# Dilated attention with its tokens ordered by residue and one softmax over three groups, and the last layer's memory keys and values computed beside it

## The chip, the cores and the metric

The kernel runs on one core of one Trainium2 chip. The time is what the device takes for one launch, in microseconds; a median over runs is compared. The engines are TensorE (PE), VectorE (DVE), ScalarE (ACT), GpSimd (POOL) and SyncE (SP), which here only issues DMAs.

## What is computed

Four layers over 256 tokens of width 1024, in float32. Layer one is causal differential attention, layer two dilated attention, each with a squared-ReLU MLP. The last two layers (l = 0, 1) mix by convolution, retention and spatial gating, attend across to a memory of 256 tokens, and have a gated MLP. The change is about layer two and the memory:

```python
DIL_GROUPS = ((128, 1), (512, 4), (2048, 16))
# 16 heads of 64, and 3 groups with own q, k, v; query t of a group attends t - j*dilation, j = 0..window/dilation
for g, (window, dilation) in enumerate(DIL_GROUPS):
    o_g, lse_g = dilated_group_attention(q[:, :, g], k_sh[:, :, g], v_sh[:, :, g], window, dilation)
...
wts = jax.nn.softmax(jnp.stack(lses, axis=0), axis=0)
o = jnp.sum(wts[..., None] * jnp.stack(outs, axis=0), axis=0)
...
mm = rmsnorm(mem, norm_mem[l])          # cross attention of layer l
k = (mm @ wk).reshape(B, M, XA_HEADS, XA_HEAD_DIM)
v = (mm @ wv).reshape(B, M, XA_HEADS, XA_HEAD_DIM)
```

q and k are normed per head and rotated. The weighting of the groups by their log-denominators equals one softmax over the scores of all three.

## The kernel before

**Weights.** All weights go through 280 tiles of 1 MB, in one fixed order (the list `tiles`). SP loads tile m into one of three buffers `raw` once tile m-3 is split (L357). ACT rounds it to `whi` (L894), DVE subtracts to get `wlo` (L1402), two tiles ahead of use: the helper `tick` does that once for each tile, at a place in each engine's program that is written by hand. TensorE then makes three products for each (hi hi, hi lo, lo hi): in `tile` 24 matmuls of 512 columns for a weight tile (L415 to L417), in `up_chunk` 48 of 256 columns, with the weights stationary and the result transposed (L636 to L638). Two tiles make a chunk of 512 output columns.

**Order.** Each engine runs its own program; semaphores named by events (`mark`, `at`) join them. Work other than tiles is put between or inside tiles by hand. PSUM has 8 banks: two for chunks (ACC), two for transposes (TB, taken in turn, each free when its reader has copied it), two for scores (SC), two for outputs (OB).

**Stages.** First attention layer (24 tiles, of which 8 are the memory keys and values of l = 0, sent out to DRAM and fetched back in l = 0), MLP (32), dilated layer (40), MLP (32), l = 0 (72), l = 1 (80, of which 8 are its own memory keys and values, made between its gates and its branch outputs, from the memory loaded and normed anew and with the keys transposed afterwards).

**The dilated layer before.** Six units, (half of the heads) x (group), of 6 tiles each: q, k, v. A chunk of q or k is evacuated by ACT with the row's scale (L959), squared (L1046), summed per head by DVE (L1470), scaled to 1/sqrt by POOL (L2071, L2072) and rotated by POOL (`rotate`, L2030 to L2037, once for each of 2 token tiles). TensorE transposes it (L385, 16 for q and k together). Attention of a unit goes beside the tiles of the next: for each of 4 pairs of heads `scores` (64-row matmuls L481, a mask added by a bf16 matmul L485; 128 keys for the first token tile, 256 for the second, whatever the dilation), `maxes` (L1482, L1484), `exps` (L974), `turn_p` (6 transposes), copies out (L929, L1539), `av` (6 products of 64 columns, L510 to L512). The three groups' outputs are weighted by `group_max`, `group_shares`, `group_outputs`, then transposed for the output projection. The last unit has no tiles to go beside: `drain_unit`.

**The start.** Constants, both token tiles of x (1 MB), then weight tiles; 16 transposes of x; the first tile is split whole.

## Time and profile before

| what | value |
|---|---|
| median of 3 runs | 1845.0 us (1843.95 to 1847.5) |
| the profiled execution: span | 1847.5 us |
| the profiled execution: its time | 1849.29 us |
| TensorE busy | 1779.7 us (96%) |
| VectorE busy | 1058.4 us (57%) |
| ScalarE busy | 923.2 us (50%) |
| GpSimd busy | 326.5 us (18%) |
| mean granted TensorE clock | 0.989 |
| moved by DMA | 306.84 MB, mean 166 GB/s |

Matmuls are pipelined, so a matmul's own duration overlaps its neighbours': what one costs is read from the distance between starts. An fp32 product of two unsplit operands shows as two matmul records. A few per cent of matmul records can be missing.

### The profile page before, as it was taken

How to read it: one execution, taken by the hardware profiler on the slowest of the kernel's cores; microseconds unless marked ns; L12 is line 12 of the kernel's file. 1: busy time of each engine (PE TensorE's matmuls, PEld its weight loads, DVE VectorE, ACT ScalarE, POOL GpSimd, SP SyncE). 2: the span in 40 equal slices, each digit the busy share in tenths (PEclk: the TensorE clock that was granted, in tenths of full speed). 3: DMA queues.
4: the chain of work that ended last, by engine and by line, in shares of the span. 5: the costliest groups of instructions: out<-in, count | busy, mean ns of one | idle time of the engine just before them, and what ended most of it. 6: DMA issues, size and time to landing. Idle time of an engine off the chain costs nothing.

```text
span 1847.5 us, 23177 instructions
## 1 busy us (share of the span) xinstructions
PE 1779.7 (96%) x9362; PEld 1500.6 (81%) x9362; DVE 1058.4 (57%) x1283; ACT 923.2 (50%) x1198; POOL 326.5 (18%) x245
## 2 busy tenths in 40 slices
PE   7899999998999999999999999999999999999997
PEld 6687999876787778999888887888888887878886
DVE  5567655563445456555547773655556747556554
ACT  6465544464565554444545455544455554554442
POOL 2820000046669661000120000000021000000000
PEclk9999999998999999999999999999999999999999
DMA  7435555552344323555654643555664454535551
GB/s 281 137 114 193 176 192 192 183 181 87 121 136 137 115 92 117 191 194 184 198 189 160 228 170 102 182 184 190 195 210 165 159 184 169 171 122 187 193 192 70
DMA packets 159322, 306.84 MB, mean 166 GB/s; under 512 B 5531, under 2 KB 53024, under 8 KB 158704
## 3 DMA queue, kind: packets, MB, share of 16 engines
q1 hardware_dynamic: 157792, 298.21, 48.6%
q0 software_dynamic: 1424, 7.14, 1.1%
q8 instruction: 75, 1.23, 0.3%
...
## 4 chain that ended last, share of the span: by engine, by line
PE 80%; POOL 7%; DVE 6%; ACT 4%; issue 2%; DMA 0%; SPq 0%; DVEq 0%; POOLq 0%; ACTq 0%
PE ps L415 21%; PE ps L417 20%; PE ps L416 20%; PE ps L385 4%; PE ps L636 4%; PE ps L638 4%; PE ps L637 4%; DVE wlo L1402 3%; ACT whi L894 2%; POOL work L2036 1%; POOL work L2030 1%; ACT work L974 1%; POOL rqk L2072 1%; POOL work L2037 1%; POOL work L2031 1%
## 5 line engine op out<-in xcount | busy, mean ns | idle before, releaser
L1402 DVE TENSOR_TENSOR wlo<-raw,whi 128x2048 fp32r<-128x2048 f32 x280 | 653.1, 2336 | 540.2 <-ACT whi L894 540.0
L415 PE MATMUL ps<-whi,hT_hi 128*128 128x512 f32 x1968 | 781.9, 397 | 7.2 <-DVE wlo L1402 2.0
L417 PE MATMUL ps<-whi,hT_lo 128*128 128x512 f32 x1968 | 767.3, 390 | 0.0
L416 PE MATMUL ps<-wlo,hT_hi 128*128 128x512 f32 x1968 | 766.2, 389 | 0.0
L894 ACT ACTIVATE whi<-raw 128x2048 fp32r<-128x2048 f32 x280 | 535.8, 1914 | 376.8 <-PE ps L417 325.0
L415 PEld LDWEIGHTS ps<-whi,hT_hi 128*128 128x128 f32 x1968 | 372.4, 189 | 87.1 <-issue 9.2
L417 PEld LDWEIGHTS ps<-whi,hT_lo 128*128 128x128 f32 x1968 | 371.4, 189 | 78.5
L416 PEld LDWEIGHTS ps<-wlo,hT_hi 128*128 128x128 f32 x1968 | 372.6, 189 | 71.3
L636 PE MATMUL ps<-hT_hi,whi 128*128 128x256 f32 x576 | 164.0, 285 | 0.1
L637 PE MATMUL ps<-hT_lo,whi 128*128 128x256 f32 x576 | 163.1, 283 | 0.0
L638 PE MATMUL ps<-hT_hi,wlo 128*128 128x256 f32 x576 | 163.1, 283 | 0.0
L385 PE MATMUL ps<-ident,work 128*128 128x128 f32 (+1 forms) x530 | 79.5, 284 | 39.3 <-POOL work L2037 21.7
L636 PEld LDWEIGHTS ps<-hT_hi,whi 128*128 128x128 f32 x576 | 110.7, 192 | 1.1 <-issue 0.5
L637 PEld LDWEIGHTS ps<-hT_lo,whi 128*128 128x128 f32 x576 | 110.7, 192 | 0.5
L638 PEld LDWEIGHTS ps<-hT_hi,wlo 128*128 128x128 f32 x576 | 110.6, 192 | 0.0
L385 PEld LDWEIGHTS ps<-ident,work 128*128 128x128 f32 (+1 forms) x530 | 64.6, 146 | 55.2 <-POOL work L2037 23.5
L959 ACT ACTIVATE work<-ps,rst 128x512 f32<-128x512 f32 (+1 forms) x88 | 59.8, 681 | 85.9 <-PE ps L417 80.3
L974 ACT ACTIVATE work<-ps,work 128x256 f32<-128x256 f32 (+1 forms) x128 | 52.2, 421 | 79.1 <-DVE work L1484 79.1
L929 ACT ACTIVATE work<-ps 128x512 f32<-128x512 f32 (+1 forms) x92 | 50.3, 563 | 72.9 <-PE ps L385 72.9
L1418 DVE SCALAR_TENSOR_TENSOR hT_lo<-ps,gT,hT_hi 128x256 fp32r<-128x256 f32 x120 | 49.7, 476 | 56.4 <-ACT hT_hi L909 56.4
L909 ACT ACTIVATE hT_hi<-ps,gT 128x256 fp32r<-128x256 f32 x120 | 47.4, 478 | 41.8 <-PE ps L385 41.8
L906 ACT ACTIVATE hT_hi<-ps 128x512 fp32r<-128x512 f32 x44 | 25.5, 598 | 77.0 <-PE ps L385 77.0
...
## 6 DMA issues: line engine op xcount, KB each, us to landing
...
```

Of the source, the lines that this page charges most:

```text
L385: ins = pe.transpose(ps[0:s.shape[1], TB + u % 2, j * P:j * P + n], s, ident[0:n, 0:n])
L415: pe.matmul(acc, xh, wh, start=start and k == 0, stop=False)
L416: pe.matmul(acc, xh, wl, start=False, stop=False)
L417: ins = pe.matmul(acc, xl, wh, start=False, stop=stop and k == kc - 1)
L636: pe.matmul(acc, wh, xh, start=k0 == k == nb % 2 == 0, stop=False)
L637: pe.matmul(acc, wh, xl, start=False, stop=False)
L638: ins = pe.matmul(acc, wl, xh, start=False, stop=k0 == 4 and k == 3 and nb % 2 == 1)
L894: sc.activation(whi[:, m % SPLIT, :], raw[:, m % RAW, :], CP).then_inc(*mark("hi_ready", ("hi", m)))
L929: sc.activation(dst, b, CP).then_inc(*mark("turned_a", ("T free", u)))
L959: ins = sc.activation(dst(t), ps[:, ACC + t, 0:n], fn, scale=scale)
L974: ins = sc.activation(prob(i, p, h)[:, a0:b0], ps[:, score_banks(i, p) + h, a0:b0], ACT.Exp, scale=SCALE, bias=mst[:, t, g, hh + h:hh + h ...
L1402: vec.tensor_tensor(wlo[:, m % SPLIT, :], raw[:, m % RAW, :], whi[:, m % SPLIT, :], ALU.subtract).then_inc(*mark("lo_ready", ("lo", m)))
```

## The change

What it does:

- Token order. In the dilated layer the 256 tokens stand at places p so that token tile t holds the tokens with residue 2t and 2t+1 modulo 4. The order is made as x's transposes are copied out of PSUM (ACT and DVE write with a stride of 64 elements), undone as the output is copied out. The row scales are permuted by 8 small matmuls (`split_scales`), the rotary table has a second copy in the new order.
- Keys. Groups with dilation 4 and 16 need only the keys of the query's own tile. A step is (pair of heads, token tile): 256 + 128 + 128 scores for each head in one bank, one mask, one maximum, one exponential, one sum over the three groups; the division is made on the probabilities (DVE), and no group weights are left. 16 steps take the place of 24.
- Products. `b_av` takes v as the stationary operand, 64 columns, and accumulates all three groups into one bank, the two heads in partitions 0 to 63 and 64 to 127; the result is already transposed, so the 16 transposes of the output go. A pair of heads has 16 products of 128 columns.
- Places. Steps, products and transposes have fixed hooks, two for each tile (in the middle and at the end). Steps of half 0 run at hooks 39 to 46, of half 1 at 71 to 78; the rotated q and k are transposed at the hooks of B_TURNS.
- 1/sqrt of the head sums moves from POOL (one pow) to DVE (12 small operations, `rsqrt`).
- Memory of l = 1. Its 8 tiles move from l = 1 to the end of the dilated layer, keys by `up_chunk`, values after them, beside half 1's steps; the memory is fetched once more (1 MB) and scaled by DVE, results go to DRAM and back as those of l = 0. l = 1's mixing then has the form of l = 0's: its 16 transposes of keys go.
- Start. x is loaded by column halves, the second one behind the first weight tile; the first weight tile is loaded and split in halves; 19 transposes of the identity that nothing reads (`warm`) are put ahead of the first tile.

```diff
...
+        B_ORDER = ([("q", 0), ("k", 0), ("v", 0), ("q", 1), ("k", 1), ("v", 1), ("q", 2), ("k", 2), ("v", 2)],
+                   [("q", 0), ("k", 0), ("q", 1), ("k", 1), ("v", 0), ("q", 2), ("k", 2), ("v", 1), ("v", 2)])
...
-        for u in units[2:]:
-            for w, c in unit_weights(u): chunk_tiles(w, c)
-        for c in (0, 512): chunk_tiles(a["b_w_o"][0], c)
+        MB = len(tiles)
+        for half in range(2):
+            for kind, g in B_ORDER[half]:
+                chunk_tiles(*unit_weights(("b", g, half))["qkv".index(kind)])
+        mem_tiles(1)
+        halves_tiles(a["b_w_o"][0])
...
-            if l:
-                mem_tiles(l)
...
         turned_at = {}
+        B_PRODUCTS, B_MEM, B_OUT = 36, 44, 48
+        B_STEPS = (39, 71)
+        B_TURNS = {13: (0, 0, 0), 18: (0, 0, 1), 23: (0, 1, 0), 28: (0, 1, 1), 33: (0, 2, 0), 38: (0, 2, 1),
+                   46: (1, 0, 0), 49: (1, 0, 1), 54: (1, 1, 0), 58: (1, 1, 1), 65: (1, 2, 0), 70: (1, 2, 1)}
+        B_MEM_TURNS = {61: 0, 63: 1}
+        last_turn = {}
...
+        def b_steps(hook):
+            half = int(hook >= B_STEPS[1])
+            i = hook - B_STEPS[half]
+            return half, i if 0 <= i < 8 else None, (i - 4) // 2 if i in (4, 6, 8, 10) else None, i - 2 if 2 <= i < 10 else None
+        def by_position(ap):
+            return ap.rearrange("p (r a) -> p a r", r=4)
+        def by_token(ap):
+            return ap.rearrange("p (a r) -> p a r", r=4)
...
                 if m >= RAW:
                     sp.wait_ge(*at("lo", m - RAW))
                 view = raw[:, slot, :].rearrange("p (k n) -> p k n", k=kc)
+                if m < 2:
+                    for t in range(T):
+                        last = sp.dma_start(x[:, t, m * 512:(m + 1) * 512], a["x"][0, t * P:(t + 1) * P, m * 512:(m + 1) * 512])
+                        last.then_inc(*mark(f"x_loaded{m}", ("xload", m) if t == T - 1 else None, 16))
+                if m == 0:
+                    src = srcs[0][0]
+                    sp.dma_start(view[:, 0:2], src[:, 0:2]).then_inc(*mark("first_half_landed", ("landed half",), 16))
+                    sp.dma_start(view[:, 2:4], src[:, 2:4]).then_inc(*mark(f"tile_landed{slot}", ("landed", 0), 16))
+                    continue
                 for n, (src, c0, w) in enumerate(srcs):
...
+                if m == MB + 29:
+                    sp.wait_ge(*at("b av", 0, 3))
+                    sp.dma_start(mem2, a["mem_2"][0].rearrange("(t p) d -> p t d", p=P)).then_inc(
+                        *mark("mem_loaded", ("mem 2",), 16))
...
+            def warm(n):
+                for _ in range(n):
+                    pe.transpose(ps[:, OB, 0:P], ident[:], ident[:])
...
+            def b_scores(half, i):
+                p, t = divmod(i, 2)
+                bank = SC + 2 * (i % 2)
+                if i >= 2:
+                    pe.wait_ge(*at("b exp", half, i - 2))
+                elif half:
+                    pe.wait_ge(*at("b exp", 0, 6 + i))
+                else:
+                    pe.wait_ge(*at("x", 2, T - 1, 1))
+                if i % 4 == 0:
+                    for g in range(G3):
+                        for s in range(2):
+                            pe.wait_ge(*at("T free", bt[half, g, s] + p // 2))
+                mine = slice(t * P, (t + 1) * P)
+                for g, keys, col in ((0, slice(0, S), slice(0, S)), (1, mine, slice(S, S + P)), (2, mine, slice(S + P, S + 2 * P))):
+                    for h in range(2):
+                        r = slice(64 * h, 64 * h + 64)
+                        pe.matmul(ps[:, bank + h, col], b_qkT[g][0][r, p, mine], b_qkT[g][1][r, p, keys], start=g == 0, stop=False)
+                for h in range(2):
+                    ins = pe.matmul(ps[:, bank + h, :], identb[:], maskb[:, 384 + 512 * t:896 + 512 * t], start=False, stop=True)
+                ins.then_inc(*mark("scored", ("b scores", half, i)))
...
+            def b_turn_p(half, i):
+                pe.wait_ge(*at("b prob", half, i))
+                bu[half, i] = turned_at["b p", half, i] = c.tu
+                for h in range(2):
+                    transposes([b_pr[i % 2][:, h, j * P:(j + 1) * P] for j in range(4)])
+            def b_av(half, p):
+                for i in (2 * p, 2 * p + 1):
+                    for h in range(2):
+                        pe.wait_ge(*at("T free", bu[half, i] + h))
+                if p == 0:
+                    for g in range(G3):
+                        pe.wait_ge(*at("b v", half, g, T - 1))
+                u = c.tu
+                pe.wait_ge(*at("T free", u - 2))
+                for t in range(T):
+                    for j, (g, kb) in enumerate(((0, 0), (0, 1), (1, t), (2, t))):
+                        for h in range(2):
+                            d = p * P + 64 * h
+                            ins = pe.matmul(ps[64 * h:64 * h + 64, TB + u % 2, t * P:(t + 1) * P], b_v[g][:, kb, d:d + 64],
+                                            b_pT[t][:, h, j * P:(j + 1) * P], start=j == 0, stop=j == 3)
+                ins.then_inc(*mark("transposed", ("T", u)))
+                same[("b av", half, p)] = ("T", u)
+                turned_at["b o", half, p] = u
+                c.tu += 1
+            def b_hook(hook):
+                half, step, p, turned = b_steps(hook)
+                if step is not None:
+                    b_scores(half, step)
+                if p is not None:
+                    b_av(half, p)
+                if turned is not None:
+                    b_turn_p(half, turned)
+                if hook in B_TURNS:
+                    b_turn(*B_TURNS[hook])
+                if hook in B_MEM_TURNS:
+                    n = B_MEM_TURNS[hook]
+                    turned_at["mem 2", n] = c.tu
+                    turn(mem2[:, :, n * 512:(n + 1) * 512], 4, lambda g: [("mem scaled 2",)])
+            def split_scales():
+                pe.wait_ge(*at("rs", 2))
+                u = turned_at["scales"] = c.tu
+                pe.wait_ge(*at("T free", u - 2))
+                pick = ident[:].rearrange("p (a r) -> p r a", r=4)
+                for t in range(T):
+                    for e in range(2):
+                        for b in range(T):
+                            q0 = 64 * e + 32 * b
+                            ins = pe.matmul(ps[q0:q0 + 32, TB + u % 2, t:t + 1], pick[:, 2 * t + e], rst[:, b:b + 1], start=True, stop=True)
+                ins.then_inc(*mark("transposed", ("T", u)))
+                c.tu += 1
...
             transposes([grows[0:N2, 1, :]])
+            warm(7)
             pe.wait_ge(*at("gains"))
             x_half(0, 0)
+            warm(8)
             x_half(0, 1)
+            warm(4)
...
+            for n in range(B_PRODUCTS):
+                ch = c.ch
+                half, kind, g = b_chunk(n)
+                free = (lambda t, half_: ("acc free", ch - 1, t)) if n % 2 == 0 else None
+                def in_tile():
+                    if n == 0:
+                        x_half(2, 1)
+                    if n == 1:
+                        turn_kv(0)
+                    b_hook(2 * n)
+                tile(hT[0] if kind == "q" else hT[1], 4 * (n % 2), ACCB, n % 2 == 0, n % 2 == 1,
+                     tx[2] if n < 2 else tkv[0] if n < 4 else None, free, (lambda: turn_kv(1)) if n == 1 else None, in_tile)
+                c.ch += n % 2
+                if n == 1:
+                    split_scales()
+                b_hook(2 * n + 1)
+            for n in range(B_PRODUCTS, B_PRODUCTS + 4, 2):
+                up_chunk(turned_at["mem 2", 0] if n == B_PRODUCTS else None, None, lambda n_: b_hook(2 * n_ + 1), n, lambda n_: b_hook(2 * n_))
+            for n in range(B_PRODUCTS + 4, B_MEM):
+                ch = c.ch
+                free = (lambda t, half_: ("acc free", ch - 1, t)) if n % 2 == 0 else None
+                tile(hT[0], 4 * (n % 2), ACCB, n % 2 == 0, n % 2 == 1, None, free, None, lambda: b_hook(2 * n))
+                c.ch += n % 2
+                b_hook(2 * n + 1)
+            ch = c.ch
+            pe.wait_ge(*at("b o split"))
+            tile(hT[1], 0, ACCB, True, False, None, lambda t, half_: ("acc free", ch - 1, t))
+            for i in (6, 7):
+                pe.wait_ge(*at("b exp", 1, i))
+            tile(hT[1], 0, SCB, True, False)
+            for p in range(4):
+                pe.wait_ge(*at("T free", turned_at["b o", 1, p]))
+            tile(hT[1], 4, ACCB, False, True)
+            c.ch += 1
...
+            def b_exps(half, i):
+                act.wait_ge(*at("b negmax", half, i))
+                if i >= 2 or half:
+                    act.wait_ge(*at("T", turned_at["b p", half, i - 2] + 1 if i >= 2 else turned_at["b p", 0, 6 + i] + 1))
+                for h in range(2):
+                    ins = sc.activation(b_pr[i % 2][:, h, :], ps[:, SC + 2 * (i % 2) + h, :], ACT.Exp, scale=SCALE,
+                                        bias=b_neg[:, i % 2, h:h + 1], accum_out=b_den[:, i % 2, h:h + 1])
+                ins.then_inc(*mark("exps", ("b exp", half, i)))
+            def b_out(half, p):
+                u = c.tu = turned_at["b o", half, p]
+                act.wait_ge(*at("T", u))
+                src = by_position(ps[:, TB + u % 2, 0:S])
+                if half:
+                    sc.activation(by_token(hT[1][0][:, 4 + p, :]), src, CP).then_inc(*mark("hi_turned", ("T hi", u)))
+                else:
+                    sc.activation(by_token(b_o[:, p, :]), src, CP).then_inc(*mark("turned_a", ("T free", u)))
...
+                    u = turned_at["scales"]
+                    act.wait_ge(*at("T", u))
+                    sc.activation(rsp[:], ps[:, TB + u % 2, 0:T], CP).then_inc(*mark("turned_a", ("T free", u)))
+                if n % 2 and n < B_MEM:
+                    b_products(n)
+                b_hook(2 * n + 1)
+                if n == B_PRODUCTS + 1:
+                    act.wait_ge(*at("acc", MB + B_PRODUCTS - 1, T - 1, 0))
+                    for p in range(4):
+                        act.wait_ge(*at("T free", turned_at["b o", 0, p]))
...
             def heads_rms(i, s):
                 for t in range(T):
                     dve.wait_ge(*at("sq", i, s, t))
-                if i or s:
-                    dve.wait_ge(*(at("mean sq", i, 0) if s else at("mean sq", i - 1, 1)))
+                if s and i < NA:
+                    dve.wait_ge(*at("mean sq", i, 0))
+                elif 0 < i <= NA and s == 0:
+                    dve.wait_ge(*at("mean sq", i - 1, 1))
                 settle(dve, vec.tensor_reduce(st[:, 24:40].rearrange("p (t h) -> p t h", t=T),
                                               sq.rearrange("p t (h d) -> p t h d", d=64), X, ALU.add),
                        "squares_read", "sq read", i, s)
+                if i >= NA:
+                    dve.wait_ge(*at("rope", i - 1, s, T - 1))
+                    rsqrt(rqk[:, s].rearrange("p t h -> p (t h)"), st[:, 24:40], 16, 1.0 / 64, "rqk", i, s)
...
+            def b_maxes(half, i):
+                bank = SC + 2 * (i % 2)
+                dve.wait_ge(*at("b scores", half, i))
+                settle(dve, vec.tensor_reduce(b_max[:, i % 2], ps[:, bank:bank + 2, :], X, ALU.max), "maxes", "b max", half, i)
+                vec.tensor_scalar(b_neg[:, i % 2], b_max[:, i % 2], -SCALE, None, ALU.mult).then_inc(
+                    *mark("negmaxes", ("b negmax", half, i)))
+            def b_shares(half, i):
+                dve.wait_ge(*at("b exp", half, i))
+                settle(dve, vec.reciprocal(b_rec[:, i % 2], b_den[:, i % 2]), "a_steps", "b rec", half, i)
+                for h in range(2):
+                    ins = vec.tensor_scalar(b_pr[i % 2][:, h, :], b_pr[i % 2][:, h, :], b_rec[:, i % 2, h:h + 1], None, ALU.mult)
+                ins.then_inc(*mark("a_ready", ("b prob", half, i)))
...
+    place = [4 * (p % 64) + 2 * t + p // 64 for t in range(T)]
+    for t in range(T):
+        for (window, r), keys in zip(((128, 1), (512, 4), (2048, 16)), (np.concatenate(place), place[t], place[t])):
+            d = place[t][:, None] - keys[None, :]
+            mask.append(np.where((d >= 0) & (d % r == 0) & (d // r <= window // r), 0.0, MASKED))
...
```

## Rows read from the trace of the kernel before

**Rows 1.** The profile's page: the span, and its chain by engine.
```profile
span 1847.5 us, 23177 instructions
...
PE 80%; POOL 7%; DVE 6%; ACT 4%; issue 2%; DMA 0%; SPq 0%; DVEq 0%; POOLq 0%; ACTq 0%
```

**Rows 2.** The view by stretches, four stages: busy us (count) by engine, clock, DMA, GB/s.
```profile
375.90:725.70 349.80, 326.08 (x1776) 264.20 (x1777) 180.92 (x212) 189.87 (x376) 225.87 (x160) 0.97 0.38 121
725.70:905.90 180.20, 180.19 (x1164) 165.22 (x1165) 99.71 (x84) 83.57 (x74) 0.00 (x0) 1.00 0.56 187
907.70:1079.60 171.90, 170.50 (x827) 142.20 (x826) 115.21 (x153) 86.72 (x84) 16.96 (x16) 1.00 0.56 190
1349.50:1569.20 219.70, 218.07 (x1051) 181.44 (x1050) 138.63 (x181) 114.55 (x116) 15.39 (x13) 1.00 0.54 180
```

**Rows 3.** TensorE in order of time, dilated stage and second MLP: start us, us, line.
```profile
513.46 0.33 PE L510 MATMUL ps<-work 128*128 128x64 f32 x2
...
514.83 0.93 PE L481 MATMUL ps<-work 64*128 64x128 f32 x8
515.69 0.50 PE L485 MATMUL ps<-maskb,identb 128*128 128x384 bf16 x2
515.89 0.53 PE L415 MATMUL ps<-whi,hT_hi 128*128 128x512 f32 x1
516.25 0.39 PE L416 MATMUL ps<-wlo,hT_hi 128*128 128x512 f32 x1
516.48 0.39 PE L417 MATMUL ps<-whi,hT_lo 128*128 128x512 f32 x1
...
760.57 0.28 PE L636 MATMUL ps<-hT_hi,whi 128*128 128x256 f32 x1
...
761.88 0.28 PE L638 MATMUL ps<-hT_hi,wlo 128*128 128x256 f32 x1
```

**Rows 4.** VectorE in order of time: the same step of two successive units.
```profile
516.23 1.02 DVE L1482 TENSOR_REDUCE mx<-ps 128x2 f32<-128x256 f32 x2 [0.24 <-PE ps L485]
...
564.91 1.02 DVE L1482 TENSOR_REDUCE mx<-ps 128x2 f32<-128x256 f32 x2 [0.24 <-PE ps L485]
```

**Rows 5.** TensorE in order of time: transposes that waited, in brackets for what.
```profile
414.49 1.27 PE L385 MATMUL ps<-ident,work 128*128 128x128 f32 x8 [2.40 <-POOL work L2037]
...
430.21 1.97 PE L385 MATMUL ps<-ident,work 128*128 128x128 f32 x8 [8.91 <-POOL work L2037]
...
631.04 1.33 PE L385 MATMUL ps<-ident,work 128*128 128x128 f32 x5 [3.56 <-POOL work L2037]
```

**Rows 6.** The view by stretches: the 7.8 us behind the longest wait.
```profile
430.20:438.00 7.80, 7.79 (x27) 6.57 (x28) 1.15 (x1) 3.11 (x3) 0.00 (x0) 0.64 0.00 0
```

**Rows 7.** GpSimd in order of time: one chunk's rotation, its first and last operation.
```profile
616.62 1.30 POOL L2030 TENSOR_TENSOR work<-work 128x512 f32<-128x512 f32 x1
...
629.94 1.04 POOL L2037 TENSOR_TENSOR work<-work,rqk 128x512 f32<-128x512 f32 x1
```

**Rows 8.** Groups by line and shape: busy us, mean ns of one, idle before.
```profile
L1470 DVE TENSOR_REDUCE st<-work 128x16 f32<-128x1024 f32 x12 | 14.5, 1212 | 2.9 <-ACT work L1046 2.9
L1769 DVE TENSOR_SCALAR wide<-wide,rst 128x1024 f32<-128x1024 f32 x2 | 1.4, 751 | 0.0
L1443 DVE SCALAR_TENSOR_TENSOR nw<-nw 128x8 f32<-128x8 f32 x6 | 1.0, 167 | 0.2
L974 ACT ACTIVATE work<-ps,work 128x256 f32<-128x256 f32 x48 | 22.3, 478 | 0.0
L2072 POOL TENSOR_TENSOR rqk<-rqk,power 128x16 f32<-128x16 f32 x12 | 34.9, 2907 | 1.0
```

**Rows 9.** TensorE in order of time: the end of the start, first products.
```profile
16.42 0.79 PE L415 MATMUL ps<-whi,hT_hi 128*128 128x512 f32 x1 [2.05 <-DVE wlo L1402]
...
19.15 0.48 PE L415 MATMUL ps<-whi,hT_hi 128*128 128x512 f32 x1
```

**Rows 10.** VectorE in order of time: splitting the third weight tile.
```profile
24.42 4.50 DVE L1402 TENSOR_TENSOR wlo<-raw,whi 128x2048 fp32r<-128x2048 f32 x2
```

715 lines of the change are left out of this document (243 added, 472 removed).

## The prediction

> **What bounds the kernel now.** I read the page first: the chain that ended last is 80% TensorE, and no other engine has more than 7% of it [rows 1]. So TensorE's own work and what it waits for set the time; work taken from another engine pays only where TensorE waits for it. Then the view by stretches, cut at the stages that change [rows 2]. The MLP between them is what TensorE does undisturbed: 180.2 us, all of it busy, at full clock. The dilated stage (40 tiles) takes 349.8 us, busy 326.1, clock 0.97. l = 0 and l = 1 differ, up to the end of their mixing, only by the memory's 8 tiles and what belongs to them: 171.9 against 219.7 us.
>
> Third, the timeline for the price of each piece, from start to start [rows 3]. A product of 512 columns is 0.23 us apart (516.25 to 516.48), which I take as 0.229: a tile of 24 is 5.49 us. One of 256 columns: 11 distances in 1.31 us, 0.119 each, so a tile of 48 is 5.7 us. The MLP agrees: 180.2 us less 16 x 5.7 and 16 transposes of x leaves 5.4 for each of its 16 other tiles. In the dilated stage a pair of heads has 6 products with the values in 1.37 us (513.46 to 514.83, 12 records, 0.114 each), scores in 0.86 us, and the mask in about 0.33 (0.20 to the next start, and that one's successor comes 0.13 late). Fourth, one whole unit: the same step of two successive units is 48.68 us apart [rows 4]. Less 6 x 5.49 for tiles and 1.8 for 16 transposes (0.11 each) this leaves 13.9, or 3.48 for a pair of heads; the pieces give 1.37 + 0.86 + 0.33 + 6 x 0.11 = 3.22, so 0.26 is switching and small waits.
>
> Undisturbed, the stage would take 40 x 5.49 + 24 x 3.48 + 144 transposes x 0.11 = 219.6 + 83.5 + 15.8 = 318.9 us. It takes 349.8: 30.9 us are waits and low clock. The largest are waits for GpSimd's rotation, 8.91, 3.56 and 2.40 us [rows 5]; behind the first TensorE does 7.8 us at a granted clock of 0.64, that is mostly at the lower of its two levels, 1.2 instead of 2.4 GHz, having idled for 8.9 us [rows 6]. Such stretches cost 0.03 x 349.8 = 10 us at most over the stage. The rest lies in the drain.
>
> **The change, part by part.**
>
> *Tiles in the dilated stage.* 44 x 5.49 + 4 x 5.75 = 264.6 us for 48 tiles.
>
> *Steps.* Scores go by columns: 0.86 x 512/384 = 1.15 us (by records, 12 instead of 8, it would be 1.29); mask 0.33 x 512/384 = 0.44; 8 transposes 0.90; switching 0.2. 2.7 x 16 = 43.1 us.
>
> *Products with values.* No row shows a stationary operand of 64 columns whose result goes to half of the partitions. Upper bound: it costs what a full one does, 32 records x 0.114 = 3.65 us for a pair of heads. Lower bound: the heads run side by side, 1.8. The nearest row is the scores, where the two heads use half of the rows each: 2 x 128 and 2 x 256 columns, 8 records that at 0.107 (128 columns) and 0.213 (256 columns: half a 512-column time) would take 1.28 one behind the other and take 0.86, a factor of 0.67. I take 0.8 of the upper bound, since halves of the columns are not halves of the rows: 3.0, x 8 = 24 us, with 14.6 and 29.2 as ends.
>
> *Other.* Transposes of q and k 96, of x 32 and of memory 16: 15.8 us. Row scales: 1.5 us (16 records at just under 0.1). Together 264.6 + 43.1 + 24 + 15.8 + 1.5 = 349.0 us.
>
> *Waits that stay or come.* (a) The scales stand between the first chunk and its evacuation: 0.7 for that evacuation and 0.5 for the copy of the scales with its handovers (a 512-column copy by ACT, estimated from its 256-column row [rows 8]), 1.2 us; behind it queue the squares, and all rotations. (b) GpSimd loses the pow, 2.9 us for each of 12, and DVE gains 12 operations at 0.167 plus gaps, about 2.4 us [rows 8]. The rotation of a chunk takes 14.4 us [rows 7]. From a chunk's end to the end of its rotation I count 3.2 (evacuation, squares) + 1.2 (sum) + 2.4 + 14.4 = 21.2. Most transposes come 4 or more tiles later and wait for nothing: the 8.9 and 2.4 us go. Two are close: q of the third group, half 0, at hook 33, three tiles and one pair of transposes behind its chunk (17.4 us: waits 3.8), and half 1's at hook 65 (three tiles and the memory's transposes, 19: waits 2.2). With them up to 3 us of low clock, since the one like them before had it too. (c) The two banks of transposes now hold the values' result as well: the second bank of the same step's transposes waits for its copy, 0.2 to 0.8 us beyond the 0.5 of the first four transposes, 8 times: 3 us. (d) The softmax's pace: a hook costs TensorE half a tile, a step and half a pair of products, 2.75 + 2.7 + 1.5 = 6.9 us. DVE has in it half a split (1.2 to 1.5), a maximum over 1024 (1.21 and 0.2), the reciprocal and two scalings of 512 (0.2 + 0.85, half of the 0.751 row each), the wait for ACT between them (two exponentials, 0.7 each as 256 take 0.478, and their sums: 2.0), in half 0 also a quarter of two head sums with 1/sqrt (0.9) [rows 8]: 6.4 to 6.9. That is even with TensorE, so I count 2 us. Sum of the waits 1.2 + 6 + 3 + 3 + 2 = 15.2. Without this cover, with DVE at 8 us, each of 16 steps would cost a microsecond more.
>
> Stage after: 349.0 + 15.2 = 364.2 us, against 349.8: **+14.4 us** for 8 tiles (44.6 us) more. Strided copies at the stage's ends (16 and 8 of 256 columns) I price like a plain one, 0.48; at double they would add some 2 us where TensorE waits for the first of them. That is above in the range. Masks and the output's transposes are hidden or gone; storing the keys and values by POOL has four tiles (22 us) until the MLP wants their buffers, fetching the memory (1 MB) three tiles in a stretch where DMA is 0.38 busy: nothing.
>
> *l = 1.* It becomes l = 0 in form: 171.9 instead of 219.7, **-47.8 us**. The fetch of its keys and values stands where that of l = 0 does, 12 tiles (66 us) ahead of its first use: nothing.
>
> *Start.* The first product is at 16.42 us, and the next five starts are 0.43 apart or more, the half clock, until 19.15 [rows 9]. It waits for the split of a whole tile, which comes behind x, at 2 MB. By halves each of the split's two steps is half as long (DVE's 2.25 for a whole one [rows 10]), so the split is no longer last. The second half of x is: it now ends the first 2 MB, some 4.3 us (ACT's and DVE's parts of a split) ahead of 16.42, and 8 transposes of 1 to 2 us follow: first product at about 13.5. The third tile's split is then late: it started at 24.42 [rows 10], behind DVE's tables and 1/sqrt, which wait for constants that land no sooner. So I count 3.0 us, not the 4 of arrival and clock (ends 1 and 4): **-3 us**, and the wait for the first rotation moves with it.
>
> Sum: 14.4 - 47.8 - 3.0 = -36.4 us. 1847.5 - 36.4 = 1811.1 for the span of a profile like this; the profiled execution's own time is 1849.29, the median 1845.0, so 1845.0 - 36.4 = 1808.6, **1809 us**.
>
> **Rivals.**
>
> 1. *The two heads' products overlap.* By the scores' rows half arrays do run side by side. Then the values cost 14.6 instead of 24 us: 1799. Against it: each product loads its own weights and the loads may not overlap.
> The Trainium skill ("TensorEngine Tiling (Array Packing)", Theoretical Speedup) says that a small stationary dimension of up to 64 can give up to two times by column tiling, which is what the lower end above amounts to; no run here shows it.
> 2. *DVE and ACT set the pace beside half 0,* and rotations come later still, since DVE's part of them queues behind steps and both share a slower stretch. A step's price then grows by 1 us (16 us less the 2 counted), waits for rotation by 3: 1826.
> 3. *Slower than before.* Every step's softmax is exposed: scores of step i wait for the exponential of i-2, the transposes of i for its scaling, two hooks or 13.8 us later. A chain is about 0.9 + 1.4 + 2 + 1.1, and up to 9 us where ACT first copies the previous step's transposes. From 13.8 us on each microsecond is one of TensorE's; a loss needs 36.4 + 3.7 over 16 steps, 2.5 us each, so hooks of 9.4 us: 1849. The slack of 5 us speaks against it.
> 4. *The move of the memory's tiles gains nothing,* as they cost in the dilated stage what they cost in l = 1 (47.8), and there is no gain but in attention: that is inside the sum, as the stage's non-tile work falls from 130.2 to 99.6.
>
> **How the numbers follow.** Forecast 0.56 (1803 to 1816 with its own unknowns), rival 1 0.14, rival 2 0.22, rival 3 0.05, something that leaves it within 0.2% (3.7 us, what a measurement of this kernel can tell from no change) 0.03. 1796 to 1828 holds the first three cases but for their edges. Faster 0.92, same 0.03, slower 0.05.
>
> **What would show it.** l = 1's mixing within 1 us of l = 0's (172). The dilated stage 355 to 370 us from its first product to the MLP's. Starts of the values' products near 0.09 apart (0.057: rival 1; 0.114: the upper end). In half 0 the stretch of hooks 39 to 46 at 6.9 us a hook; near 8 with DVE over 90% busy is rival 2. Waits of TensorE for POOL of some 4 and 2 us, none of 8.9. First product at 13.5 us. I would be wrong if TensorE waits for DVE's splits or scaling at most steps, or if strided copies cost several times the plain ones.

## The result and the profile after

The changed kernel takes 1840.75 us (median of 7, 1838.17 to 1841.78) against 1845.02 us (median of 7, 1843.95 to 1848.69): ratio 0.9968, 95% interval 0.9958 to 0.9979. It is 4.3 us faster, not 36, and outside the range. The two profiled executions are a little further apart, with spans of 1839.7 and 1847.5 us; the accounts below are of these 7.8 us.

First the view by stretches of the changed kernel: the dilated stage, the MLP behind it, the mixing of l = 0 and of l = 1 from first to last residual; then l = 1's in the kernel before, cut in the same way (columns as in [rows 2]).

```profile
374.10:765.90 391.80, 350.72 (x2006) 287.90 (x2017) 252.50 (x351) 190.93 (x258) 187.81 (x124) 0.97 0.41 138
766.00:946.00 180.00, 180.00 (x1165) 165.03 (x1164) 97.79 (x84) 83.50 (x74) 0.00 (x0) 1.00 0.55 187
942.20:1119.80 177.60, 176.07 (x854) 146.56 (x854) 118.63 (x158) 89.52 (x89) 16.89 (x16) 1.00 0.54 189
1383.95:1561.60 177.65, 176.13 (x854) 146.56 (x853) 118.46 (x159) 88.98 (x89) 15.79 (x14) 1.00 0.54 184
```

```profile
1343.86:1569.23 225.37, 223.62 (x1078) 185.83 (x1077) 141.65 (x186) 116.97 (x121) 15.39 (x13) 1.00 0.53 178
```

l = 1 has given back 225.37 - 177.65 = 47.7 us; 47.8 was forecast. The dilated stage went from 349.8 [rows 2] to 391.8 us: +42.0 where +14.4 was forecast. The start gave about 2.4 (v's first residual at 183.8 instead of 186.2 us). 42.0 - 47.7 - 2.4 = -8.1 us, and the spans differ by 7.8. So nearly all that is missing is missing in one stage.

TensorE's waits in that stage, by what ended them (us in total, times, longest), the six largest groups:

```profile
PE ps L417 <- POOL work L2008: 15.1, 4, 5.7
PE ps L617 <- DVE work L1584: 7.4, 4, 4.0
PE ps L417 <- DVE hT_lo L1449: 3.1, 4, 1.3
PE ps L417 <- DVE work L1584: 3.1, 3, 1.6
PE ps L417 <- DVE work L1767: 2.5, 1, 2.5
PE ps L591 <- ACT work L1043: 2.3, 1, 2.3
```

L2008 is the rotation's last operation (L2037 in [rows 5]), L1584 VectorE's copy of turned probabilities. TensorE is idle for 391.8 - 350.7 = 41.1 us; before it was 23.7 [rows 2].

GpSimd in order of time, the first operation of the first six rotated chunks of the stage and, in brackets, what GpSimd waited for before it:

```profile
397.16 3.18 POOL L2001 TENSOR_TENSOR work<-work 128x512 f32<-128x512 f32 x1 [229.42 <-DVE rqk L1476]
...
412.65 3.19 POOL L2001 TENSOR_TENSOR work<-work 128x512 f32<-128x512 f32 x1 [1.04 <-DVE rqk L1476]
...
433.44 3.19 POOL L2001 TENSOR_TENSOR work<-work 128x512 f32<-128x512 f32 x1 [2.29 <-DVE rqk L1476]
...
448.75 3.19 POOL L2001 TENSOR_TENSOR work<-work 128x512 f32<-128x512 f32 x1 [0.83 <-DVE rqk L1476]
...
469.32 3.18 POOL L2001 TENSOR_TENSOR work<-work 128x512 f32<-128x512 f32 x1 [2.09 <-DVE rqk L1476]
...
485.71 3.21 POOL L2001 TENSOR_TENSOR work<-work 128x512 f32<-128x512 f32 x1 [2.09 <-DVE rqk L1476]
```

From the start of a query's rotation to the end of its key's GpSimd takes 34.0, 33.8 and 34.7 us (ends at 431.14, 467.23 and 504.03). TensorE brings such a pair every 6 tiles and 16 transposes, 6 x 5.5 + 1.8 = 34.8 us; before, the four softmax steps lay in between and a unit took 48.7 us [rows 4]. So GpSimd is almost never free, but it does not fall behind from pair to pair: ahead of the second and the third query chunk it waits 2.3 and 2.1 us for 1/sqrt (`rqk`), whose sum had waited for ScalarE's squares. What costs is within the pair: the key chunk comes two tiles behind the query chunk, its 1/sqrt runs beside the query's rotation, and its own rotation beside VectorE's splits.

VectorE in order of time shows what that does to 1/sqrt. It is shown for the first chunk (GpSimd idle) and, from L1503 at 405.01 on, for the second (GpSimd rotating):

```profile
394.50 0.17 DVE L1468 TENSOR_SCALAR nw<-st 128x16 f32<-128x16 f32 x1
394.71 0.18 DVE L1469 TENSOR_SCALAR nw<-nw 128x16 int32<-128x16 int32 x1
...
396.80 0.18 DVE L1476 SCALAR_TENSOR_TENSOR rqk<-nw 128x16 f32<-128x16 f32 x1
...
405.01 1.22 DVE L1503 TENSOR_REDUCE st<-work 128x16 f32<-128x1024 f32 x1 [2.53 <-ACT work L1096]
406.27 0.17 DVE L1468 TENSOR_SCALAR nw<-st 128x16 f32<-128x16 f32 x1
406.48 1.21 DVE L1469 TENSOR_SCALAR nw<-nw 128x16 int32<-128x16 int32 x1
...
409.33 1.16 DVE L1476 SCALAR_TENSOR_TENSOR nw<-nw 128x16 f32<-128x16 f32 x1
...
412.30 0.17 DVE L1476 SCALAR_TENSOR_TENSOR rqk<-nw 128x16 f32<-128x16 f32 x1
```

The same twelve operations on 16 elements take 2.5 us alone and 6.2 us beside a rotation. It works the other way too: L2001 above takes 3.18 us at 397.16, where VectorE is subtracting split tiles, and 1.30 in [rows 7], where VectorE is idle. In half 0 a query chunk's rotation lasts 14.3 to 14.5 us and a key chunk's 18.3 to 18.5, against 14.4 in [rows 7].

The chain of one key chunk, the one with the longest wait (third group, half 0, hook 38), from the views in order of time of four engines: the chunk's second half is copied out, its squares are summed, GpSimd ends the query's rotation, VectorE ends 1/sqrt, GpSimd ends the key's rotation (its first operation is the 485.71 above), TensorE transposes.

```profile
478.20 0.69 ACT L1019 ACTIVATE work<-ps,rsp 128x512 f32<-128x512 f32 x1 [1.97 <-PE ps L456]
...
480.04 1.22 DVE L1503 TENSOR_REDUCE st<-work 128x16 f32<-128x1024 f32 x1 [2.62 <-ACT work L1096]
481.29 1.22 DVE L1468 TENSOR_SCALAR nw<-st 128x16 f32<-128x16 f32 x1
...
482.55 1.06 POOL L2008 TENSOR_TENSOR work<-work,rqk 128x512 f32<-128x512 f32 x1
...
485.36 0.18 DVE L1476 SCALAR_TENSOR_TENSOR rqk<-nw 128x16 f32<-128x16 f32 x1
...
502.99 1.04 POOL L2008 TENSOR_TENSOR work<-work,rqk 128x512 f32<-128x512 f32 x1
...
504.08 1.97 PE L417 MATMUL ps<-ident,work 128*128 128x128 f32 x8 [5.70 <-POOL work L2008]
```

GpSimd was free at 483.61, but 1/sqrt was ready only at 485.54. TensorE stood at the transposes from 498.38 on, 20.2 us after the copy at 478.20; the chain took 25.8.

The dilated products with the values, by their starts:

```profile
538.77 0.88 PE L617 MATMUL ps<-work 128*64 128x128 f32 x12 [2.26 <-DVE work L1584]
539.45 0.42 PE L617 MATMUL ps<-work,nat 128*64 128x128 f32 x4
539.66 0.85 PE L617 MATMUL ps<-work 128*64 128x128 f32 x12
540.32 0.42 PE L617 MATMUL ps<-work,nat 128*64 128x128 f32 x4
```

16 records from 538.77 to 539.66: 0.056 each; by the distances between starts, low clock included, the eight pairs of the stage come to 16.0 us. The first product of the kernel:

```profile
13.26 0.50 PE L454 MATMUL ps<-whi,hT_hi 128*128 128x512 f32 x1 [0.21 <-DVE wlo L1430]
13.59 0.39 PE L455 MATMUL ps<-wlo,hT_hi 128*128 128x512 f32 x1
```

### The profile page after: what moved, and what is told of

The parts are those of the page before. It is cut to its first block, busy times and chain, and to the rows that moved or that the text cites. A ratio compares the mean times of both kernels' runs of the same rounds, so it can differ in the third digit from the quotient of the medians.

```text
span 1839.7 us, 23151 instructions
## 1 busy us (share of the span) xinstructions
PE 1758.1 (96%) x9387; PEld 1487.4 (81%) x9397; DVE 1107.2 (60%) x1395; ACT 897.0 (49%) x1049; POOL 288.9 (16%) x210
## 4 chain that ended last, share of the span: by engine, by line
PE 79%; DVE 9%; POOL 6%; ACT 4%; issue 2%; DMA 1%; DVEq 0%; SPq 0%; POOLq 0%; ACTq 0%
PE ps L454 20%; PE ps L456 20%; PE ps L455 20%; PE ps L673 4%; PE ps L674 4%; PE ps L675 4%; PE ps L417 4%; DVE wlo L1422 2%; POOL work L2001 1%; POOL work L2007 1%; POOL work L2002 1%; ACT whi L946 1%; POOL work L2008 1%; POOL work L2003 1%; PE ps L910 1%
## 5 line engine op out<-in xcount | busy, mean ns | idle before, releaser
L1422 DVE TENSOR_TENSOR wlo<-raw,whi 128x2048 fp32r<-128x2048 f32 x279 | 656.9, 2359 | 448.5 <-ACT whi L946 448.5
L454 PE MATMUL ps<-whi,hT_hi 128*128 128x512 f32 x1936 | 765.6, 395 | 8.9 <-DVE wlo L1422 2.9
L673 PE MATMUL ps<-hT_hi,whi 128*128 128x256 f32 x640 | 183.1, 286 | 0.0
L674 PE MATMUL ps<-hT_lo,whi 128*128 128x256 f32 x640 | 181.5, 284 | 0.0
L675 PE MATMUL ps<-hT_hi,wlo 128*128 128x256 f32 x640 | 181.4, 283 | 0.0
L673 PEld LDWEIGHTS ps<-hT_hi,whi 128*128 128x128 f32 x640 | 123.3, 193 | 0.9
L674 PEld LDWEIGHTS ps<-hT_lo,whi 128*128 128x128 f32 x640 | 123.3, 193 | 0.6
L675 PEld LDWEIGHTS ps<-hT_hi,wlo 128*128 128x128 f32 x640 | 123.2, 192 | 0.0
L2001 POOL TENSOR_TENSOR work<-work 128x512 f32<-128x512 f32 x32 | 60.6, 1893 | 306.1 <-DVE rqk L1476 304.3
L2002 POOL TENSOR_TENSOR work<-work 128x256 f32<-128x256 f32 x32 | 54.8, 1711 | 0.0
L1019 ACT ACTIVATE work<-ps,rst 128x512 f32<-128x512 f32 (+1 forms) x44 | 29.1, 670 | 49.5 <-PE ps L456 44.1
```

What stands on the lines that cost most here:

```text
L454: pe.matmul(acc, xh, wh, start=start and k == 0, stop=False)
L673: pe.matmul(acc, wh, xh, start=k0 == k == nb % 2 == 0, stop=False)
L674: pe.matmul(acc, wh, xl, start=False, stop=False)
L675: ins = pe.matmul(acc, wl, xh, start=False, stop=k0 == 4 and k == 3 and nb % 2 == 1)
L1422: vec.tensor_tensor(wlo[:, m % SPLIT, :], raw[:, m % RAW, :], whi[:, m % SPLIT, :], ALU.subtract).then_inc(*mark("lo_ready", ("lo", m)))
L2001: g_.tensor_tensor(d_a, src, cos, ALU.mult)
```

## The experiments

Theory after the result: the stage loses its time in the chain from a chunk over squares, sum, 1/sqrt and rotation to its transposes at fixed hooks. Rivals: that 1/sqrt stands on VectorE now; the strided copies; the mutual slowing of VectorE and GpSimd, without any chain. Times are medians, ratios are to runs of the kernel before beside them, with 95% intervals; where two kernels differ by 2 to 4 us their intervals touch or overlap, and the difference is no more than likely.

**Without the rotation.** In the dilated chunks GpSimd does only the last multiplication:

```diff
+ if i >= NA:
+     g_.tensor_tensor(q_, q_, bc(rqk[:, s, t], 2, 64), ALU.mult)...
+     continue
```

> The changed kernel, with GpSimd's rotation of the dilated q and k left out: one multiplication by the head's scale stays of five operations, on 12 chunks of 2 tiles. Its time says what GpSimd's work costs the changed kernel, be it by waits or by slowing VectorE. Theory P (GpSimd's rotation is what the dilated stage waits for): TensorE's four waits for it (15.1 us) and their low clock go, the stage falls from 391.8 to about 370 us, the kernel to about 1819. Theory V (VectorE is late: 1/sqrt, maxima and scalings in one queue, stretched by GpSimd's work beside it): the waits go too, and the splits of weight tiles no longer take 3 us and more beside GpSimd; the stage falls to about 360. If neither is the cause the stage stays above 380.

**1/sqrt on GpSimd**, as one power, as it was before:

```diff
- rsqrt(rqk[:, s]..., st[:, 24:40], 16, 1.0 / 64, "rqk", i, s)   # VectorE
...
- if i < NA:
+ if True:   # GpSimd: mean square and power, now for all units
```

> The changed kernel with one part undone: the 1/sqrt of the head sums in the dilated stage is again a scale and a pow on GpSimd (0.5 + 2.9 us for each of 12 chunks), not 12 small operations on VectorE. Theory V: VectorE is rid of 12 x 2.5 us, more where they were stretched, half 0's steps come closer to the 6.0 us a hook of half 1, kernel 5 to 12 us faster than the changed one (1840.75). Theory P: GpSimd has 37 us more in its queue and rotations end later: 3 to 10 us slower.

**Without 1/sqrt.** VectorE writes mean square plus eps in its place (one operation for twelve):

```diff
- rsqrt(rqk[:, s]..., st[:, 24:40], 16, 1.0 / 64, "rqk", i, s)
+ settle(dve, vec.tensor_scalar(rqk[:, s]..., st[:, 24:40], 1.0 / 64, EPS, ALU.mult, ALU.add), ...)
```

> The changed kernel with the 1/sqrt in the dilated stage left out: one operation on VectorE instead of 12, none on GpSimd; the heads are scaled by the mean square instead. Its time is the price of the 12 operations with nothing in their place. Theory V: 10 to 18 us faster than the changed kernel, rotations start 2 to 5 us earlier and the two largest waits for them (5.7 and 4.1 us) halve. Theory P: at most the 2 to 5 us by which rotations start earlier, once or twice.

**No strided copies.** `by_position` and `by_token` return the operand as it is, so tokens stay in order and the masks no longer fit them:

> The changed kernel with the order of tokens by residue left out of the copies: the copies of x's transposes (ACT and VectorE, 16 each) and of the outputs are contiguous, so attention sees tokens in natural order under masks for the other order. Everything else is the same work. Strided copies of 256 columns take about 0.7 us on ACT and 0.66 on VectorE by their group means, contiguous ones 0.48. If they lie on the path at the stage's start, the kernel is 3 to 6 us faster; if they are hidden, under 1.5.

Measured: without the rotation 1808.66 us (ratio 0.9793, 0.9779 to 0.9806); 1/sqrt on GpSimd 1840.98 (0.9961, 0.9947 to 0.9975); without 1/sqrt 1812.96 (0.9816, 0.9802 to 0.9829); no strided copies 1837.30 (0.9949, 0.9936 to 0.9961). The stage without the rotation, then without 1/sqrt, by stretches:

```profile
374.80:733.30 358.50, 341.22 (x2016) 281.58 (x2017) 227.00 (x351) 190.41 (x258) 54.96 (x28) 1.00 0.45 150
```

```profile
374.60:737.30 362.70, 342.72 (x2016) 282.71 (x2017) 220.46 (x219) 190.35 (x258) 179.38 (x124) 0.99 0.45 149
```

The rotation accounts for 32 us; the stage falls to 358.5, theory V's 360 and not P's 370. Which engine computes 1/sqrt makes no difference, which neither theory had (V 5 to 12 us faster, P 3 to 10 slower): with the power TensorE waits 25.7 us for the rotation instead of 15.1 and 7.9 for VectorE's copies instead of 10.5. On either engine 1/sqrt stands between sum and rotation. Without 1/sqrt 28 us go, more than either theory had, though GpSimd is almost as busy (179 us for 188): it needs no lighter GpSimd, only a shorter way to the rotation's start. There GpSimd's own work becomes the limit: the first key chunk's scales are ready at 406.61 us, and its rotation starts at 411.79, when the query's has ended. The 32 and the 28 us are two ways to remove the same waits and don't add. The strided copies cost some 3.5 us, within the 3 to 6 expected where they lie on the path. At full clock TensorE's own work in the stage is 341 us.

**Second round: start the rotation early.** Four of the five operations need only the copied chunk; only the last multiplication waits:

```diff
- pool.wait_ge(*at("sq", i, s, t)); pool.wait_ge(*at("rqk", i, s))
+ pool.wait_ge(*at("raw", i, s, t))
  ...four operations...
+ pool.wait_ge(*at("sq", i, s, t)); pool.wait_ge(*at("rqk", i, s))
  g_.tensor_tensor(src, d_a, norm, ALU.mult)
```

> Edit: GpSimd starts the rotation of a dilated query or key chunk as soon as the chunk has been copied out of PSUM; its first four operations need neither the squares nor 1/sqrt, and only its last multiplication now waits for both. VectorE's twelve-step 1/sqrt stays where it is. Theory A (the stage's lost time is the length of the chain from chunk to squares, sum, 1/sqrt, rotation and fixed place of the transposes): the squares, their sum and 1/sqrt, 4 to 8 us a chunk, now lie beside the rotation; TensorE's waits for the last rotation operation, 15.1 us in the stage, fall to 5 us or less, the stage goes from 391.8 to 365 to 382 us and the kernel to 1812 to 1831 us. Theory B (it is the mutual slowing of VectorE and GpSimd, of which there is now more, as 1/sqrt then always runs beside a rotation): the rotations and 1/sqrt lengthen by what the overlap saves, the stage loses under 5 us, 1836 to 1842 us.

**The same with 1/sqrt as a power on GpSimd** between these four and the last:

> Edit: as the early rotation, and 1/sqrt is again one power on GpSimd, issued between the first four rotation operations of the first row block and its last multiplication, so that GpSimd does it at a point where the squares have long been summed. Theory A (latency of the chain alone): VectorE loses twelve small operations a chunk, GpSimd gains about 3 us a chunk behind work that it does anyway; the kernel is within 3 us of the early rotation alone, 1810 to 1832 us. Theory B (what counts is VectorE's load and the time that both engines are busy at once): this one is more than 3 us faster than the early rotation alone. Theory C (GpSimd's own load, 188 us in a 392 us stage, is the bound around hook 33): it is slower than the early rotation alone by 2 us or more.

**Both heads in one half of the columns:**

```diff
- for j, (g, kb) in ...:
-     for h in range(2):
+ for h in range(2):
+     for j, (g, kb) in ...:
...
- ps[64 * h:64 * h + 64, TB + u % 2, t * P:(t + 1) * P]
+ ps[0:64, TB + u % 2, t * P + 256 * h:(t + 1) * P + 256 * h]
```

> Edit: in the dilated products with the values both heads write partitions 0 to 63 of the bank, at different columns, one head after the other, in place of head 0 into partitions 0 to 63 and head 1 into 64 to 127 in turn; the number and size of the matmuls is the same, the output is not the reference's. Theory A (the short pitch of the 32 records of a half, 0.062 us, comes from two matmuls running side by side in the two halves of TensorE's columns): the pitch rises to 0.10 to 0.12 us, a pair of products from 2.0 to 3.2 to 3.8 us, the eight pairs cost 10 to 15 us more of TensorE's time, and the kernel is 5 to 15 us slower than 1840.75 us, less what the waits of the stage hide. Theory B (the pitch is that of such a matmul alone, 64 columns of weights and 128 moving columns): pitch and time stay, 1838 to 1843 us.

**No filler transposes at the start** (the calls of `warm` removed):

> Edit: the 19 filler transposes that run on TensorE while it waits for the third to fifth split weight tile at the start are left out; nothing else changes. Theory A (they only fill a wait, and keep the granted clock up in it): without them the start's own work runs at the lower clock for longer, the mark of the first residual comes 0 to 2 us later and the whole is 0 to 2 us slower than the changed kernel's 1840.75 us (1840.7 to 1843). Theory B (they hold the first chunk up, since each must end before the tile that has arrived can start): 1 to 2 us faster, 1838.7 to 1839.7 us. The dilated stage, 391.8 us, stays as it is in both.

Measured: early rotation 1824.93 us (0.9880, 0.9866 to 0.9893), and 1824.85 with the power: theory A in both. TensorE's wait for the rotation fell from 15.1 to 3.6 us (one wait) in the first; with the power it was 13.3 us (three), while VectorE's copies were waited for less, 7.2 instead of 9.4 us: GpSimd's load against VectorE's, and no difference in the sum. Without the fillers 1840.61 us (0.9959, 0.9947 to 0.9972), no difference: the first product starts at 14.05 instead of 13.26 us, at half the clock, and nothing of that reaches the end. Both heads in one half: 1851.15 us (1.002, 1.001 to 1.003), 10.4 slower, theory A. Its products by their starts:

```profile
537.90 0.84 PE L617 MATMUL ps<-work 128*64 128x128 f32 x6 [2.26 <-DVE work L1584]
538.58 0.38 PE L617 MATMUL ps<-work,nat 128*64 128x128 f32 x2
538.80 0.82 PE L617 MATMUL ps<-work 128*64 128x128 f32 x6
```

8 records from 537.90 to 538.80, 0.112 each against 0.056: in the changed kernel, where the two heads take turns and halves, two products do run side by side. Over 8 pairs of 32 records that is 14 us, of which 10 reach the end.

**Third round: VectorE's queue.** On top of the early rotation, ScalarE makes VectorE's 16 copies of turned probabilities too:

```diff
  plain(b_pT[turned % 2][:, 0, :])
+ plain(b_pT[turned % 2][:, 1, :])                                   # ScalarE
- vec.tensor_copy(b_pT[turned % 2][:, 1, :], ps[:, TB + u % 2, :])   # VectorE
```

> Edit: on top of the early rotation (1824.9 us), ScalarE copies both banks of turned probabilities of a step; so far ScalarE copied head 0's and VectorE head 1's, 16 copies of 0.68 us. Theory A (what is left of the loss is VectorE's queue: TensorE waits 9.4 us in the stage for its copy, behind maxima, sums and 1/sqrt): VectorE is rid of 11 us, these waits fall under 3 us, the kernel takes 1816 to 1822 us. Theory B (two copies one behind the other on ScalarE are later than two side by side, and ScalarE's exponentials come later by 0.7 us a step): the wait moves to ScalarE, 1823 to 1830 us.

**The same move by itself**, with the rotation as it was:

> Edit: the same move of VectorE's copies to ScalarE, made to the changed kernel (1840.7 us) by itself, with the rotation as it was. Theory A (VectorE's queue and the chain of the rotation are two losses that add): as much faster as between the early rotation without and with this edit. Theory B (one queue: with the copies gone from VectorE the sums and 1/sqrt come sooner too, so the wait for the rotation shrinks as well): more than that, 1828 to 1834 us. If ScalarE's own load counts (191 us busy in the stage): no faster than 1839.

**The early rotation in the kernel before:**

> Edit: the kernel before the change (1845.0 us), with the rotation of its dilated chunks started early in the same way, the power on GpSimd between the first four operations and the last multiplication. TensorE waits 16.1 us there for the last rotation operation (8.9, 3.6, 2.4 and one more). Theory A (the same chain cost the kernel before as much as it costs the changed one): 10 to 16 us faster, 1829 to 1835, and the change is worth no more with the chain cut than without. Theory B (the 8.9 us are the drain of the last unit, where squares and sum lie beside an idle GpSimd, so some 4 to 5 us go in the drain and half of the others): 4 to 9 us faster, 1836 to 1841, so that with the chain cut the change is worth 11 to 16 us, not 4.

**Memory turned later** (`B_MEM_TURNS = {62: 0, 64: 1}`), beside the first two edits:

> Edit: early rotation, ScalarE's copies, and the eight transposes of the second layer's memory one half tile later (hooks 62 and 64 in place of 61 and 63). TensorE waited 2.3 to 2.5 us at hook 61 for VectorE's scaling of the memory. Expected if that wait only needs half a tile of other work: 1.5 to 2.5 us faster than without; if VectorE's queue simply goes on behind (copies of the turned memory then later than the chunk that needs the bank): within 1 us.

Measured: 1821.51 us (0.9862, 0.9849 to 0.9876), 3.4 below the early rotation alone; by itself 1836.38 (0.9947, 0.9934 to 0.9959), 4.4 below the changed kernel. The two add, theory A in both, though part of the wait moved to ScalarE (5.5 us for its copy of the output). With the memory turned later the wait for its scaling went, and those for the rotation grew from 3.6 to 9.9 us: 1823.85 us (0.9878, 0.9865 to 0.9892), 2.3 above the kernel without this move, where 1.5 to 2.5 us less or a difference under 1 us had been expected. The kernel before with the early rotation takes 1836.16 us (0.9950, 0.9937 to 0.9964), 9 to 10 us below itself; TensorE's waits for the rotation fell from 16.1 to 7.1 us. That is theory B's number, but not its reason: the 8.9 us wait [rows 5] stands behind the first unit, not in the drain, and a first wait of 7.1 us is what stays. So with the chain shortened in both, the change is worth about 11 us by the medians (1836.16 to 1824.93) and 13 by the ratios, not 4.3.

**Fourth round: chain or mutual slowing.** As without the rotation, but GpSimd does its four operations all the same, on constant tables, behind the multiplications, and nobody waits for them:

```diff
  g_.tensor_tensor(q_, q_, bc(rqk[:, s, t], 2, 64), ALU.mult)...
+ for _t in range(T if t and (i, s) != (NU - 1, 1) else 0):
+     ...the four operations, from tabs into rope_a and rope_b...
```

> Edit: as the kernel without the rotation (1808.7 us), but GpSimd does the rotation's first four operations all the same, for both row blocks of 11 of the 12 chunks, behind the two multiplications with 1/sqrt; they read the tables only and nothing waits for their result (the output is not the reference's). Theory A (what the rotation costs is the length of the chain): the kernel stays within 4 us of 1808.7 us. Theory B (it costs by slowing VectorE, whose busy time in the stage was 252 us with the rotation and 227 us without it): VectorE's busy time goes back to 240 to 252 us, and the kernel takes 1820 us or more. Both: between 1813 and 1820.

**Sum and 1/sqrt behind the softmax step** of the odd hook, on top of early rotation and ScalarE's copies:

```diff
- heads_rms(NA + G3 * half + g, int(kind == "k")); b_hook(2 * n + 1)
+ b_hook(2 * n + 1); heads_rms(NA + G3 * half + g, int(kind == "k"))
```

> Edit: early rotation and ScalarE's copies (1821.5 us); VectorE's sum of squares and 1/sqrt of a chunk, up to now ahead of the softmax step of the odd hook, come behind it. Theory A (VectorE's queue is what delays the steps of half 0): the steps gain more than the chain of the rotation loses, since that has GpSimd's first operations beside it: 1815 to 1820 us. Theory B (the last multiplication is late now): 1822 to 1830 us, with TensorE's wait for GpSimd, 3.6 us, growing.

**Power on GpSimd,** early rotation and ScalarE's copies together:

> Edit: early rotation, ScalarE's copies, and 1/sqrt as a power on GpSimd. Theory A (VectorE's load is what is left): it has 12 operations a chunk less and 16 copies less than the changed kernel, 1814 to 1819 us. Theory B (GpSimd's chain takes over, as in the early rotation with the power, where TensorE waited 13.3 us for it against 3.6): the same as without the power, 1820 to 1824 us.

Measured: the idle rotation 1816.55 us (0.9839, 0.9824 to 0.9853), between the theories: of the 32 us, 24 are gone as soon as nothing waits for the rotation's length; 8 come back by GpSimd's mere presence (the slowing, and multiplications that may queue behind idle operations, though TensorE has no wait for GpSimd here). This does not part chain from slowing altogether: the 24 us hold what VectorE's work adds to the chain's own length. Its stage, and VectorE's groups by line and shape with the rotation idle, then with none (busy us, mean ns of one):

```profile
374.70:741.60 366.90, 343.81 (x2006) 283.45 (x2015) 254.45 (x351) 190.34 (x258) 171.33 (x116) 0.99 0.45 147
```

```profile
L1422 DVE TENSOR_TENSOR wlo<-raw,whi 128x2048 fp32r<-128x2048 f32 x49 | 125.5, 2575 | 49.7 <-ACT whi L946 49.7
L1568 DVE TENSOR_SCALAR work<-work 128x512 f32<-128x512 f32 x32 | 19.0, 636 | 0.6
L1503 DVE TENSOR_REDUCE st<-work 128x16 f32<-128x1024 f32 x12 | 14.6, 1220 | 26.8 <-ACT work L1096 26.8
L1474 DVE SCALAR_TENSOR_TENSOR nw<-nw 128x16 f32<-128x16 f32 x36 | 10.7, 298 | 1.2
L1471 DVE TENSOR_SCALAR nw<-nw 128x16 int32<-128x16 int32 x12 | 6.0, 498 | 0.4
```

```profile
L1422 DVE TENSOR_TENSOR wlo<-raw,whi 128x2048 fp32r<-128x2048 f32 x49 | 118.7, 2428 | 63.9 <-ACT whi L946 63.9
L1503 DVE TENSOR_REDUCE st<-work 128x16 f32<-128x1024 f32 x12 | 14.6, 1219 | 30.1 <-ACT work L1096 30.1
L1568 DVE TENSOR_SCALAR work<-work 128x512 f32<-128x512 f32 x32 | 14.1, 483 | 0.6
L1474 DVE SCALAR_TENSOR_TENSOR nw<-nw 128x16 f32<-128x16 f32 x36 | 6.3, 175 | 1.2
L1471 DVE TENSOR_SCALAR nw<-nw 128x16 int32<-128x16 int32 x12 | 2.1, 174 | 0.4
```

The same 351 instructions of VectorE's take 254.5 us with the idle rotation and 227.0 without: 27 us, of which 7 are in the splits (2575 instead of 2428 ns), 5 in the scalings (636 instead of 483) and most of the rest in the small operations of 1/sqrt (298 and 498 instead of 175 in the two groups shown), none in the sums (1220, 1219).
The Trainium skill ("GPSIMD Engine Reference", Specifications) says that GpSimd's SBUF interfaces are shared with VectorE, and that VectorE's instructions contend if they are in a two-port mode or have two SBUF inputs. These rows agree as far as they go: the sums over one SBUF operand keep their 1.22 us, and the operations with two (L1422, L1474) lengthen. The scalings and L1471 have one and lengthen too, which the other case would cover; no row shows the mode.

The sum behind the step gives 1819.24 us (0.9854, 0.9838 to 0.9870), 2.3 lower, which is no more than likely: theory A's number, and the fastest kernel here, 21.5 us below the changed one and 27 below the one before. With the power on GpSimd 1823.07 us (0.9872, 0.9858 to 0.9887), theory B: no gain from freeing VectorE of it.

## Why the prediction was wrong

- *l = 1:* -47.8 forecast, -47.7 measured. *Start:* -3 forecast, about -2.4; the first product at 13.26 us (forecast 13.5). Both are close, though what the first product waited for last, by 0.2 us, was the split's first half and not x.
- *TensorE's own work in the stage:* 349.0 forecast, 341.2 measured at full clock. The products with the values alone are 8 us, 24 forecast and 16 measured: rival 1's mechanism is true, shown by the kernel that puts both heads in one half. I had taken 0.8 of the upper bound, leaning on the scores' 0.67, for which there was no reason but nearness. This miss went the kernel's way and hid part of the loss.
- *The step that failed is the waits that stay or come, 15.2 us: they are 391.8 - 341.2 = 50.6 us,* 41.1 of idle time and 9.5 of low clock (350.7 - 341.2). The waits for the rotation are 15.1 (6 forecast), those for VectorE's copies of turned probabilities 10.5 (5 for the banks and the softmax's pace), the low clock 9.5 (3), and the rest 15.5, in many small waits of up to 2.5 us, of which I had only the first chunk's 1.2. Within it the sentence "Most transposes come 4 or more tiles later and wait for nothing" is wrong in its count and in the price behind it.

The count: going by the order of the chunks and B_TURNS, 4 of the 12 come 4 or more tiles behind their chunk (hooks 13, 18, 23, 28), the other 8 come 3 or 3.5 behind (two of those beside softmax steps). I priced only the two query chunks at 3 tiles, hooks 33 and 65. For 3.5 tiles, 19.2 us, or 20.1 with the query's transposes, my own 21.2 would already have given a wait of 1 to 2 us.

The price: the four waits are all for key chunks, and their chains are longer than I had them, in the two parts that run beside the other engine's work (us; the second column is from the start of the sum to the start of the rotation). Copy and squares, forecast at 3.2, took 1.8 us from the second half's copy on.

| hook, tiles behind | sum and 1/sqrt | GpSimd free, counted from the sum's start | rotation | TensorE waited |
|---|---|---|---|---|
| forecast | 3.6 | not asked | 14.4 | |
| 28, 4.5 | 8.2 | 7.4 | 18.5 | 2.5 |
| 38, 3.5 | 5.7 | 3.6 | 18.3 | 5.7 |
| 58, 3.5 | 3.9 | before it | 18.2 | 4.1 |
| 70, 3.5 | 5.0 | 2.9 | 18.6 | 2.8 |

I had not asked whether GpSimd is free when a key chunk comes, either. At hook 28 it is not for 7.4 us; at the other three it was free by the 3.6 us at which I had 1/sqrt ready, so there its load as such cost nothing. As an estimate from these rows: with the 1.8 as measured, 3.6 and 14.4 us, each of the four rotations would have ended 0.1 to 2.8 us before TensorE came. So it is the lengthening of both engines' work beside each other, in a chain whose places had no slack for it; that the chain's length is what costs is shown by the early rotation, the share of the lengthening in it is argued. The 5.7 us stand at hook 38, which the whole softmax of half 0 waits behind.

Luck: at hooks 33 and 65, where I had 3.8 and 2.2 us, TensorE waited for no rotation. At hook 33 the rotation ended at 483.61 and the transposes started at 483.67 us, after hook 28's wait of 2.5 had held TensorE back.

- *VectorE's 1/sqrt* was taken at 2.4 us from rows of an idle neighbour [rows 8]. It is 2.5 alone and 6.2 beside a rotation; from sum to rotation 3.9 to 8.2 us pass, where I had 1.2 + 2.4 = 3.6.
- *The softmax's pace:* 2 us counted, with 6.9 us a hook for TensorE. The first scores of half 0 start at 510.5 and the eighth at 563.8 us: 7.6 a hook, 5 us more, behind VectorE's copy (10.5 us of waits in the stage). From the first to the eighth VectorE is busy for 39.4 of 53.3 us, 74%, not the 90% of rival 2:

```profile
510.48:563.78 53.30, 41.21 (x283) 31.70 (x287) 39.40 (x69) 23.80 (x46) 24.21 (x20) 0.97 0.18 60
```

Its turn came late, I think since sums and 1/sqrt stood ahead; putting them behind the step gave 2.3 us, no more than likely. Rival 2 names both places of the loss and put it at 1826, 17 us above the forecast; it was 32.
- *Strided copies:* nothing or 2 us forecast, 3.5 measured.
- *Slips in the sums* that move nothing: the 8 tiles more are 264.6 - 219.6 = 45.0 us, not 44.6; 0.8 of 3.65 is 2.9, not 3.0; VectorE's parts of a hook in half 0 add up to 6.6 to 6.9 us, not 6.4 to 6.9.

What the experiments leave: with the chain out of the way and VectorE's copies moved, 1819.24 us against the forecast 1809; of the remaining waits in the stage the largest are one for ScalarE's copy of 3.9 us at 531 us, one for the rotation of 3.6 and one for a split of 2.4. How much of them is again the mutual slowing is open: no run takes it away and leaves GpSimd's work.
